# The expert sum in four quarters, and the end of the kernel in that form

## The edit

The sum of the v rows now goes to one bank in another form: each pick's row is cut in four quarters of 256 columns, and quarter q is added in column group q, over all picks and all partition copies at once. So the sum stands as 4 quarters x 32 tokens on the partitions and 256 features along the free axis, with no fold. Residual, gate and final weight are turned to that form by 24 matmuls ahead of the first pick, and ScalarE copies them to SBUF. Gate, residual, squares and norm are then done in that form, and the norm's sum over the quarters is one matmul onto one column. Groups of picks are 4, but the last eight are 2, 2, 2, 1, 1, and a group is weighed one dot after its last, or at once from pick 24 on. The output has the new form and is put in order on the host.

```diff
@@ -139,7 +139,10 @@
 BACK_SLOTS = 6
 ROW_SLOTS = FRONT_SLOTS + BACK_SLOTS
 ROWS_EARLY = 3
-PICK_STEP = 4
+PICK_GROUPS = [(j, 4) for j in range(0, PICKS - 8, 4)] + [(j, 2) for j in range(PICKS - 8, PICKS - 2, 2)] + [(PICKS - 2, 1), (PICKS - 1, 1)]
+GROUP_OF = {j + i: g for g, (j, n) in enumerate(PICK_GROUPS) for i in range(n)}
+PROMPT = PICKS - 8
+QUARTER = D // GROUPS
 
 EIGHT = 8
 
@@ -412,9 +415,11 @@
         expert = put("expert", [P, PICKS], dt=U32)
         dots = put("dots", [P, PICKS])
         pick_w = put("pick_w", [P, PICKS])
-        acc_sb = put("acc_sb", [P, D])
+        own_line = put("own_line", [P, 3, QUARTER])
+        same_line = put("same_line", [P, GROUPS, OWN])
+        line_sum = put("line_sum", [P, 1])
         own_add = put("own_add", [P, DC, OWN])
-        result = put("result", [P, DC, OWN])
+        result = put("result", [P, QUARTER])
         assert top[0] <= ffn_end
 
         psum = ctx.enter_context(nc.psum_tensor("psum", [P, 8, 512], F32))
@@ -466,6 +471,8 @@
             at, n = VEC[name]
             return vec[:, at:at + n]
 
+        shift_a, scale_a, gate_a, shift_f, scale_f, gate_f = (modv[:, k * DC:(k + 1) * DC] for k in range(6))
+
         def over_tokens(cols, n):
 
             return cols.unsqueeze(2).broadcast_to([P, n, OWN])
@@ -522,7 +529,7 @@
         OWN_UNITS = 4
         own_score_bank = [bank[5], bank[3], bank[1], bank[4]]
         query_banks = [bank[6], bank[1]]
-        acc_banks = [bank[1], bank[2]]
+        expert_sum = bank[2][:, 0:QUARTER]
 
         def rows_of(j):
             n = j % ROW_SLOTS
@@ -548,7 +555,7 @@
                 else:
                     sp.dma_start(ring[:, t % RING, :], weights[t if t < T_Q2 else t - N_Q2]).then_inc(landed[t % RING], 16)
             sp.wait_ge(s["result_set"], 1)
-            sp.dma_start(out, result[:, :, :]).then_inc(s["out_stored"], 16)
+            sp.dma_start(out, result[:, :]).then_inc(s["out_stored"], 16)
             sp.wait_ge(s["out_stored"], 16)
 
         @block.gpsimd
@@ -899,14 +906,17 @@
 
             act.wait_ge(s["gate_shift_set"], G_HEADS)
             nc.scalar.activation(gate[:, :], gate[:, :], ACT.Exp).then_inc(s["gate_exp_set"], 1)
-            for j in range(0, PICKS, PICK_STEP):
-                act.wait_ge(s["dots_set"], j + PICK_STEP)
-                nc.scalar.activation(pick_w[:, j:j + PICK_STEP], dots[:, j:j + PICK_STEP], ACT.Gelu).then_inc(s["gelu_set"], 1)
+            act.wait_ge(s["rows_turned"], 1)
+            nc.scalar.activation(own_line[:, 0:2, :], bank[3][:, :].rearrange("p (a n) -> p a n", n=QUARTER), ACT.Copy).then_inc(s["line_set"], 1)
+            act.wait_ge(s["rows_turned"], 2)
+            nc.scalar.activation(own_line[:, 2, :], bank[4][:, 0:QUARTER], ACT.Copy).then_inc(s["line_set"], 1)
+            nc.scalar.activation(same_line[:, :, :], cst2("same_token").unsqueeze(1).broadcast_to([P, GROUPS, OWN]), ACT.Copy).then_inc(s["line_set"], 1)
+            for j, n in PICK_GROUPS:
+                act.wait_ge(s["dots_set"], j + n)
+                nc.scalar.activation(pick_w[:, j:j + n], dots[:, j:j + n], ACT.Gelu).then_inc(s["gelu_set"], 1)
 
             log_exp_tables()
-            act.wait_ge(s["v_used"], PICKS)
-            nc.scalar.activation(acc_sb[:, 0:512], acc_banks[0][:, :], ACT.Copy).then_inc(s["acc_set"], 1)
-            factors(own_features)
+            factors((rstd, bank[0][:, 0:1], 1, D))
 
         @block.tensor
         def _(pe):
@@ -1335,20 +1345,31 @@
                 ins.then_inc(s["token_x_turned"], 1)
 
 
+            def turn_to_line(dst, of):
+
+                for c in range(DC):
+                    q, part = divmod(c, 2)
+                    ins = nc.tensor.matmul(dst[q * OWN:(q + 1) * OWN, part * P:(part + 1) * P], of(c), ident[:, :], start=True, stop=True)
+                return ins
+
+            turn_to_line(bank[3][:, 0:QUARTER], lambda c: own_resid[:, c, :])
+            turn_to_line(bank[3][:, QUARTER:2 * QUARTER], lambda c: gate_f[:, c:c + 1].broadcast_to([P, OWN])).then_inc(s["rows_turned"], 1)
+            turn_to_line(bank[4][:, 0:QUARTER], lambda c: vcols("final")[:, c:c + 1].broadcast_to([P, OWN])).then_inc(s["rows_turned"], 1)
+
+
             for j in range(PICKS):
-                if j % PICK_STEP == 0:
-                    pe.wait_ge(s["weighted_set"], j // PICK_STEP + 1)
+                pe.wait_ge(s["weighted_set"], GROUP_OF[j] + 1)
                 pe.wait_ge(rows_landed[j % ROW_SLOTS], 16 * (j // ROW_SLOTS + 1))
-                rows = slice(j % GROUPS * OWN, (j % GROUPS + 1) * OWN)
-                for half in range(2):
-                    ins = nc.tensor.matmul(acc_banks[half][rows, :], weighted[:, j, :], rows_of(j)[:, D + 512 * half:D + 512 * (half + 1)],
-                                           start=(j < GROUPS), stop=(j >= PICKS - GROUPS))
+                for q in range(GROUPS):
+                    ins = nc.tensor.matmul(expert_sum[q * OWN:(q + 1) * OWN, :], weighted[:, j, :], rows_of(j)[:, D + q * QUARTER:D + (q + 1) * QUARTER],
+                                           start=(j == 0), stop=(j == PICKS - 1))
                 ins.then_inc(s["v_used"], 1)
 
 
-            pe.wait_ge(s["acc_set"], 2)
-            fold(bank[3], acc_sb, range(DC)).then_inc(s["folded"], 1)
-            sum_own(OWN)
+            pe.wait_ge(s["line_set"], 3)
+            pe.wait_ge(s["line_squared"], 1)
+            nc.tensor.matmul(bank[0][:, 0:1], same_line[:, :, :].rearrange("p q n -> p (q n)"), line_sum[:, 0:1],
+                             start=True, stop=True).then_inc(s["norm_summed"], 1)
 
         @block.vector
         def _(dve):
@@ -1624,7 +1645,6 @@
             for k in (1, 4):
                 ins = nc.vector.tensor_scalar(modv[:, k * DC:(k + 1) * DC], modv[:, k * DC:(k + 1) * DC], 1.0, None, ALU.add)
             step(ins)
-            shift_a, scale_a, gate_a, shift_f, scale_f, gate_f = (modv[:, k * DC:(k + 1) * DC] for k in range(6))
             dve.wait_ge(s["second_landed"], 2 * 16)
             add_outputs(1)
             low_to(T_KV2 + 2)
@@ -1851,35 +1871,46 @@
                                          gate_sum[:, :].unsqueeze(2).broadcast_to([P, G_HEADS, TOPK]), ALU.mult))
 
 
-            def weigh(j):
-                picks = slice(j, j + PICK_STEP)
-                dve.wait_ge(s["gelu_set"], j // PICK_STEP + 1)
+            def weigh(g):
+                j, n = PICK_GROUPS[g]
+                dve.wait_ge(s["gelu_set"], g + 1)
+                if n == 1:
+                    nc.vector.scalar_tensor_tensor(out=weighted[:, j, :], in0=cst2("same_token"), scalar=pick_w[:, j:j + 1],
+                                                   in1=gate[:, j:j + 1].broadcast_to([P, OWN]), op0=ALU.mult,
+                                                   op1=ALU.mult).then_inc(s["weighted_set"], 1)
+                    return
+                picks = slice(j, j + n)
                 step(nc.vector.tensor_tensor(pick_w[:, picks], pick_w[:, picks], gate[:, picks], ALU.mult))
                 settle()
-                shape = [P, PICK_STEP, OWN]
+                shape = [P, n, OWN]
                 nc.vector.tensor_tensor(weighted[:, picks, :], cst2("same_token").unsqueeze(1).broadcast_to(shape),
                                         pick_w[:, picks].unsqueeze(2).broadcast_to(shape), ALU.mult).then_inc(s["weighted_set"], 1)
 
+            settle()
+            weighed = [0]
             dve.wait_ge(s["token_x_set"], 2)
             for j in range(PICKS):
                 dve.wait_ge(rows_landed[j % ROW_SLOTS], 16 * (j // ROW_SLOTS + 1))
                 row = rows_of(j)[:, 0:D]
                 nc.vector.tensor_tensor_reduce(row, row, token_x[:, :], 1.0, 0.0, ALU.mult, ALU.add, dots[:, j:j + 1]).then_inc(s["dots_set"], 1)
-                if j >= PICK_STEP and j % PICK_STEP == PICK_STEP // 2:
-                    weigh(j - PICK_STEP // 2 - PICK_STEP)
-            weigh(PICKS - PICK_STEP)
-
-
+                done = j + 1 if j >= PROMPT else j
+                while weighed[0] < len(PICK_GROUPS) and sum(PICK_GROUPS[weighed[0]]) <= done:
+                    weigh(weighed[0])
+                    weighed[0] += 1
+
+
+            resid_line, gate_line, final_line = (own_line[:, i, :] for i in range(3))
+            dve.wait_ge(s["line_set"], 2)
             dve.wait_ge(s["v_used"], PICKS)
-            nc.vector.tensor_copy(acc_sb[:, 512:1024], acc_banks[1][:, :]).then_inc(s["acc_set"], 1)
-            dve.wait_ge(s["folded"], 1)
-            add_gated(bank[3], gate_f)
-            dve.wait_ge(s["own_resid_set"], 2)
-            own_squares(own_resid, 1)
+            step(nc.vector.tensor_tensor(gate_line, gate_line, expert_sum, ALU.mult))
+            settle()
+            step(nc.vector.tensor_tensor(resid_line, resid_line, gate_line, ALU.add))
+            settle()
+            nc.vector.tensor_tensor_reduce(gate_line, resid_line, resid_line, 1.0, 0.0, ALU.mult, ALU.add, line_sum[:, 0:1]).then_inc(s["line_squared"], 1)
```

(12 more changed lines are left out.)

## The computation

```python
def peer(h, w_query, sub_keys, expert_u, expert_v):
    ...
        g = jax.nn.softmax(best_s, axis=-1)            # 8 heads x 16 picks for each token
        u = expert_u[idx]
        act = jax.nn.gelu(jnp.einsum('cd,chkd->chk', xb, u), approximate=False)
        w = (g * act).astype(xb.dtype)
        return jnp.einsum('chk,chkd->cd', w, expert_v[idx])
...
        x = x + g_f[:, None, :] * peer(h, ...)
    return rmsnorm(x, final_norm)
```

## Where the time went without the edit

| | |
|---|---|
| time, median of 3 runs | 541.15 us (540.14 to 541.35) |
| the profiled execution: time | 542.01 us |
| its span, slowest core (5) | 539.3 us; cores 534.0 to 539.3 |
| granted TensorE clock, mean | 0.883 on core 5, 0.880 to 0.891 over all |
| busy PE, DVE, ACT, POOL | 80%, 62%, 37%, 14% |
| DMA in the chain that ended last | 16% |
| final multiply starts, store is issued | 536.73 us, 537.18 us |

### One profiled run, no edit

How to read it: one execution, slowest core, us unless ns; L and a number is a source line. 1 busy time by engine, 2 the same in 40 slices (tenths; PEclk the granted TensorE clock), 3 DMA queues, 4 the chain that set the end, 5 groups by cost and what they waited for, 6 DMA issues and landing times.

```text
span 539.3 us, 7635 instructions; the slowest of 8 cores (534.0 to 539.3 us)
## 1 busy us (share of the span) xinstructions
PE 432.8 (80%) x2990; PEld 342.4 (63%) x2990; DVE 336.3 (62%) x701; ACT 198.6 (37%) x393; POOL 78.0 (14%) x115
## 2 busy tenths in 40 slices
PE   6799998899999999999999999997988402222335
PEld 2579986667799999999999998786634200000002
DVE  0777778772779787877878755743533993443442
ACT  1853226974574435344353443643412110000001
POOL 2400110000301111101110000400000633333100
PEclk9699999999999999999999999998988655656656
DMA  8999979000999999999997554699431699999970
GB/s 215 341 225 307 323 227 325 12 2 15 275 320 337 347 302 350 336 328 327 331 306 248 191 167 140 204 315 344 161 110 47 205 330 345 341 343 339 346 241 10
DMA packets 32883, 134.51 MB, mean 249 GB/s; under 512 B 3952, under 2 KB 4336, under 8 KB 28496
## 3 DMA queue, kind: packets, MB, share of 16 engines
q0 software_dynamic: 14704, 71.63, 40.8%
q1 hardware_dynamic: 18000, 62.35, 35.5%
q10 hardware_dynamic: 144, 0.06, 0.1%
HBM read 133.87 MB, written 0.16 MB: 249 GB/s over the span
## 4 chain that ended last, share of the span: by engine, by line
PE 68%; DMA 16%; DVE 6%; ACT 4%; issue 3%; POOL 2%; POOLq 0%; DVEq 0%; ACTq 0%
PE psum L1091 15%; PE psum L962 12%; PE psum L964 11%; PE psum L963 11%; DMA front_rows<-experts,expert 7%; DMA back_rows<-experts,expert 5%; PE psum L1176 3%; PE psum L1344 3%; DMA line_consts<-const 2%; PE psum L1063 2%; DMA ring<-weights 2%; PE psum L1049 2%; PE psum L1182 1%; PE psum L1122 1%; POOL front_rows L608 1%
## 5 line engine op out<-in xcount | busy, mean ns | idle before, releaser
L962 PE MATMUL psum<-x_high,w_high 128*128 128x256 f32 (+1 forms) x528 | 151.9, 288 | 6.4 <-DVE x_low L1409 3.4
L964 PE MATMUL psum<-x_high,ring_low 128*128 128x256 f32 (+1 forms) x528 | 150.0, 284 | 0.0
L963 PE MATMUL psum<-x_low,w_high 128*128 128x256 f32 (+1 forms) x528 | 149.7, 284 | 0.0
L1372 DVE TENSOR_TENSOR ring_low<-ring,w_high 128x1024 fp32r<-128x1024 f32 x96 | 116.6, 1220 | 15.8 <-ACT w_high L656 15.8
L962 PEld LDWEIGHTS psum<-x_high,w_high 128*128 128x128 f32 x528 | 100.6, 191 | 11.7 <-issue 10.2
L656 ACT ACTIVATE w_high<-ring 128x1024 fp32r<-128x1024 f32 x96 | 98.4, 1052 | 19.3 <-DMA ring<-weights 13.8
L963 PEld LDWEIGHTS psum<-x_low,w_high 128*128 128x128 f32 x528 | 100.8, 191 | 1.0 <-issue 0.2
L964 PEld LDWEIGHTS psum<-x_high,ring_low 128*128 128x128 f32 x528 | 100.7, 191 | 0.0
L1344 PE MATMUL psum<-front_rows,weighted 128*32 128x512 f32 x80 | 20.7, 1010 | 50.4 <-DVE weighted L1860 50.4
L795 ACT ACTIVATE silu_sb<-psum 128x256 f32<-128x256 f32 x22 | 8.5, 387 | 98.2 <-PE psum L964 98.2
L1344 PEld LDWEIGHTS psum<-front_rows,weighted 128*32 128x32 f32 x80 | 3.9, 159 | 63.3 <-DVE weighted L1860 56.5
(11 more groups left out here) (282 smaller groups left out, 619.2 us busy)
## 6 DMA issues: line engine op xcount, KB each, us to landing
ring<-weights SPq DMA_DIRECT2D x110, 512.0 KB, 10.8
ada_later<-w_ada POOLq DMA_DIRECT2D x36, 512.0 KB, 9.5
ada_slots<-w_ada POOLq DMA_DIRECT2D x12, 512.0 KB, 9.1
late<-weights POOLq DMA_DIRECT2D x12, 512.0 KB, 14.1
ring<-weights_q SPq DMA_DIRECT2D x8, 384.0 KB, 3.0
bias<-bias_line POOLq DMA_DIRECT2D x3, 512.0 KB, 11.9
small_sb<-small POOLq DMA_DIRECT2D x1, 1536.0 KB, 15.4
x_in<-x_t SPq DMA_DIRECT2D x4, 272.0 KB, 9.7
```

The costliest lines, as they stand in the source:

```text
L962: nc.tensor.matmul(b[:, 0:n], cut_cols(high, c), xh, start=(c == 0), stop=False)
L963: nc.tensor.matmul(b[:, 0:n], cut_cols(high, c), xl, start=False, stop=False)
L964: ins = nc.tensor.matmul(b[:, 0:n], cut_cols(low, c), xh, start=False, stop=(c == DC - 1))
L1372: nc.vector.tensor_tensor(ring_low[:, u % RING, :], ring[:, u % RING, :], w_high[:, n % HIGHS, :].bitcast(F32), ALU.subtract).then_inc(s[" ...
```

## Timing with the edit

Run time went down by 1.1%.

| | before | after |
|---|---|---|
| time, median of 4 executions | 541.05 us | 535.79 us |
| ratio after / before | | 0.989 (0.986 to 0.992) |
| the profiled execution: time, span of its slowest core | 542.01, 539.3 us | 535.61, 533.8 us |
| first gather to start of the last dot, mean of 8 cores | 103.5 us (101.5 to 104.8) | 103.4 us (102.3 to 105.0) |
| start of the last dot to end of the span, mean of 8 cores | 14.2 us (13.2 to 15.1) | 8.25 us (8.2 to 8.3) |

The kernel is 5.3 us faster. The last two rows are read from each core's timeline: the first gather issued by GpSimd, the last of the 32 dots on VectorE (its row has just landed then), and the core's span.

The account below looks back on a forecast made before the run. The prediction took the gathers of the expert rows to bound the kernel where the change acts. Savings behind the last row, 3.2 + 2.9 + 0.6 + 0.4 + 0.1 = 7.2 us, take 541.15 to 533.9 us, range 532.0 to 536.3.

Parts of the forecast that it names:

- The gathers bound the stage: Gather stage: earlier weighting frees row slots sooner, but the queue is full, so the last row still reaches VectorE at 524.27.
- The four quarters of a pick overlap: Sum of v rows on TensorE: quarters keep four column groups busy within one pick, about 0.9 us for each pick.
- the strongest way to the other side: Sum of v rows: quarters don't overlap, 3.4 us a pick, sum lags up to 16 us, about 550 us; chance slower 0.03.
- The v sum behind the last row: After the last gathered row: only the last pick's matmuls remain, done near 526.9 instead of 530.09, saving 3.2 us.
- Copy, fold and the rest of the end: After the v sum: copy and fold go, 2.9 us; squares in one pass 0.6, final product 0.4, Ln and Exp 0.1.
- The turning of residual, gate and weight costs nothing: Ahead of the first weighting: the turning matmuls and copies fall in idle time and cost nothing.
- The table load: Ln and Exp table load after the last Gelu: 1.3 us, ends near 527 and stays hidden.

## Looking back

### Why the prediction was right, and which term was too large

The prediction said 533.9 us (532.0 to 536.3), faster. Measured were 535.79 us, ratio 0.989: inside the range, 1.9 us above the forecast. The mechanism held, and one term of the sum was too large.

**Main cause.** The change takes work from behind the last gathered row. From the start of the last row's dot to the end the eight cores needed 14.2 us in the mean before and 8.25 after, while the stage ahead of it stayed at 103.5 and 103.4 us. Two steps make it up, about 3 us each: beside a kernel before of 541.67 us, the kernel with quarters and the new end but groups of four to the last took 538.68 us, ratio 0.994 (0.992 to 0.996); the small last groups bring that to 535.61, ratio 0.988 (0.985 to 0.992). The small groups need the quarters: put into the old form alone they took 540.88 us, ratio 0.998 (0.9965 to 0.9998).

**The gathers bound the stage: right.** The prediction held that slots freed sooner cannot make rows land sooner, because the queue is full. The changed kernel's gathers took about 30 us from issue to landing where they took 21 before, and landed no sooner; with the slots freed about 6 us later, nearly as late as before, the time was 535.52 against 535.61 us.

**The four quarters of a pick overlap: right.** Four picks took 3.68 us and one took 1.13, so the strongest way to the other side, quarters that do not overlap, 3.4 us a pick and about 550 us, did not come. The Trainium skill (TensorE: Matmul & The Clock Gate, Why this matters for your kernels) says that outputs of few rows, each placed in a column group of its own, run at the same time. By that rule, the trace agrees: 8 matmul instructions in four groups took 1.08 us, where one behind another, at the 0.43 us step of such instructions at this clock, they would take 3.4. A lone pick kept whole in one column group ran its four instructions one behind another, 1.92 us even at the full clock.

**The v sum behind the last row: the term that was mis-sized.** "Saved: 3.2 us" was read from core 5 at 1.2 GHz: v sum done 5.8 us after the last dot's start, and forecast 2.6 after the change. Two things were off. First, core 2 had the same span of 539.3 us, and there the sum was done after 4.6 us (525.53 to 530.16), since its clock had risen to 2.4 GHz for the last picks. Second, the changed kernel needs 2.9 us (525.58 to 528.52): 0.6 from dot to matmul, and 1.13 and not 0.9 for the pick. So core 2, one of the two slowest before and the slowest after, gained 1.7 us by this term and not 3.2. That is 1.5 of the 1.9 us. Core 5 itself did gain 2.9 us by it and ended at 532.5 us; core 2, whose last dot started later both before (525.53 against 524.27) and after (525.58 against 524.22), ended at 533.8. The mistake was to take one core's tail for that of every core, without asking at what clock the others ran it.

**Copy, fold and the rest of the end: right.** Forecast 2.9 + 0.6 + 0.4 + 0.1 = 4.0 us. These are no copy and fold, one pass for squares and their sum, one product less at the end, and a shorter norm. On core 2 the time from the finished v sum to the end fell from 539.3 - 530.16 = 9.1 us to 533.8 - 528.52 = 5.3, that is 3.9 before rounding. Together 1.7 + 3.9 is the 5.5 us by which that core's span fell, within rounding.

**The turning of residual, gate and weight costs nothing: right**, as far as it can be seen: the matmuls end near 428.5 us on core 2, TensorE then stands idle for 18.66 us until the first weights are there, and first gather to last dot is unchanged. The table load of 1.28 us that ScalarE needs for Ln and Exp still ends before the norm needs it. The last of the turning matmuls and the first of the v sum, on core 2 after:

```profile
427.75 0.71 PE L1352 MATMUL psum<-ident,vec 128*32 128x128 f32 x16
447.11 1.51 PE L1364 MATMUL psum<-front_rows,weighted 128*32 128x256 f32 x12 [18.66 <-DVE weighted L1886]
```

**Not in the forecast: the clock gives back part of such a gain.** Before, the last eight picks stood in line, and TensorE worked without a gap on cores 2 and 5; on core 2 the granted clock rose from 0.50 to 1.00 on the way. Now each lone pick is 1.1 us of work between gaps, and on every core the clock is at 0.50 (1.2 GHz) for the last pick and for the norm's sum. The Trainium skill (TensorE: Matmul & The Clock Gate, Part 1: The HAM clock gate) has the clock at half rate when the engine is idle and at full rate when it is busy; both levels show in this trace. The clock also accounts for a miss in an experiment: with the small groups put into the old form alone, the lone pick was expected to take 3.4 us and took 1.92, at a clock of 1.00, and the last dot to the end fell to 12.8 us. What the low clock costs at the end of the new form is small and can be read: in the kernel with groups of four to the last the norm's sum took 0.37 us at 1.00, on five cores, and 0.57 at 0.50, on the other three. The last pick never ran at 1.00; in the gather stage of the changed kernel two picks took 1.94 us at 0.50 and 1.07 at 1.00 (core 0, 502.02 us), from which one may estimate about half a microsecond less for the 1.13 us pick.

### What to carry to other kernels

When a stream of gathers bounds a stage, count what is left to do after the last one lands: it is paid in full, while here the work ahead of it, and slots freed about 6 us sooner, changed nothing. Spread one item over the column groups rather than one item per group, so that the last item alone is cheap; and lay out the sum so that residual, gate and norm need no change of form behind it. Read the tail on every core that ends near the last, with its clock, before summing: two cores with the same span here had tails of 13.8 and 15.0 us.

### What the runs showed of the hardware that was not expected

Four matmul instructions of 512 columns, one behind another in one column group, stepped 0.43 us at a granted clock of 1.00, where rounds of the same instructions in the kernel before, at 0.50, stepped 0.86 us. In the old form with small groups the last pick had 1.00 on all eight cores, behind a stretch of serial picks, while the last pick in quarters had 0.50 on all eight. The clock can also stand high when the work is just over: with four picks last, in quarters, it stood at 1.00 on core 4 through 1.59 us in which TensorE did nothing, and the 0.37 us matmul behind them had it. A gather issued while others are queued took 21.3, 24.0 or 30.4 us to land in three kernels whose 32 rows took the same time to land (103.4 to 104.0 us from the first gather to the last dot): this time measures the queue, not the memory.
